# Laying the keys and values of a block compression out by token phase

### Which function is being tuned?

```python
def compress_tokens(t, pos, w1, w2):          # t: (1, 512, 4 groups, 64)
    nc = (s - COMP_BLOCK) // COMP_STRIDE + 1   # (512 - 32) // 16 + 1 = 31 windows
    idx = np.arange(nc)[:, None] * COMP_STRIDE + np.arange(COMP_BLOCK)[None, :]
    blocks = t[:, idx] + pos.astype(t.dtype)[None, None, :, None, :]
    flat = blocks.transpose(0, 1, 3, 2, 4).reshape(b, nc, g, COMP_BLOCK * d)
    return jax.nn.gelu(flat @ w1) @ w2         # w1: 2048 x 256, w2: 256 x 64
...
kc = compress_tokens(k_cmp, cmp_pos[0], cmp_w1[0], cmp_w2[0])
vc = compress_tokens(v_cmp, cmp_pos[1], cmp_w1[1], cmp_w2[1])
```

### What was edited?

`stg`, `dk` and `dv` keep the tokens by phase. Token 16 t + 2 m + q (q is 0 or 1, m is 0 to 7) lies in `stg` in plane q, block m, place t. Each block has 32 tokens and then two columns of the position embedding, so a plane has 8 x 34 = 272 columns. VectorE now writes the embedding into `stg` and takes the four panels through a view that reads every sixteenth token. The copies put plane 0 on the lower and plane 1 on the upper 64 partitions, and a matmul reads 33 neighbouring columns of each group. The parameters hold the embedding in the new order, and some buffers move.

```diff
-          ("dskip", NZ), ("norm_w", NZ), ("c", KD), ("ada_b", 48), ("pos", 32), ("w2", 256), ("cw", 8 * 3)]
+          ("dskip", NZ), ("norm_w", NZ), ("c", KD), ("ada_b", 48), ("pos", 64), ("w2", 256), ("cw", 8 * 3)]
...
-        DW = 544
-        dk = sb("dk", [P, 4, DW], F32, at(48))
-        dv = sb("dv", [P, 4, DW], F32, at(56.5))
+        WIN = 32
+        PW = 8 * (WIN + 2)
+        dk = sb("dk", [P, 4, PW], F32, at(48))
+        dv = sb("dv", [P, 4, PW], F32, at(52.25))
+        stg = sb("stg", [P, 4, 2, PW], F32, at(56.5))
...
-        stg = sb("stg", [P, 4, S], F32, at(115))
...
-                pe.wait_ge(s_pos, 2)
                 pe.wait_ge(s_ev, kv + 1)
                 w1, dup = (w1_k, dk) if kv == 0 else (w1_v, dv)
                 for hh in range(2):
                     for m in range(16):
+                        at_ = (m % 8) * (WIN + 2) + m // 8
                         mm = pe.matmul(bank[kv][:, hh * 132:(hh + 1) * 132], w1[:, m, hh * P:(hh + 1) * P],
-                                       dup[:, :, 2 * m:2 * m + 16 * 32 + 1:16], start=m == 0, stop=m == 15)
+                                       dup[:, :, at_:at_ + WIN + 1], start=m == 0, stop=m == 15)
                 mm.then_inc(s_cm, 1)
...
+                act.wait_ge(s_pos, 2 * kv + 2)
                 act.wait_ge(s_ev, taken(2 * kv + 1))
                 for half in range(2):
                     for a in range(2):
-                        act.dma_start(dup[half * HD:(half + 1) * HD, a:a + 3:2, 0:S - half],
-                                      stg[a * HD:(a + 1) * HD, 2 * kv:2 * kv + 2, half:S]).then_inc(s_dup[kv], 16)
+                        act.dma_start(dup[half * HD:(half + 1) * HD, a:a + 3:2, :],
+                                      stg[a * HD:(a + 1) * HD, 2 * kv:2 * kv + 2, half, :]).then_inc(s_dup[kv], 16)
...
-            for kv, dup in enumerate((dk, dv)):
-                pos = par[:, COL["pos"] + 16 * kv:COL["pos"] + 16 * kv + 16]
-                dve.tensor_copy(dup[:, :, S:DW:2], pos.unsqueeze(1).to_broadcast([P, 4, 16])).then_inc(s_pos, 1)
+            for c in range(V_FIRST):
+                pos = par[:, COL["pos"] + 32 * (c // 2):COL["pos"] + 32 * (c // 2) + 32]
+                to = stg[:, c, :, :].rearrange("p q (m t) -> p q m t", m=8)[:, :, :, WIN:WIN + 2]
+                dve.tensor_copy(to, pos.rearrange("p (q m j) -> p q m j", q=2, m=8)).then_inc(s_pos, 1)
+
+            def by_phase(x):
+
+                return x.rearrange("p (t m q) -> p q m t", m=8, q=2)
 
             def nsa_take(c, b):
                 dve.wait_ge(s_pe, c + 1)
+                if c < V_FIRST:
+                    to = stg[:, c, :, :].rearrange("p q (m t) -> p q m t", m=8)[:, :, :, 0:WIN]
+                    dve.tensor_tensor(to, by_phase(bank[b][:, :]), by_phase(rstd_b[:, :]), ALU.mult)\
+                        .then_inc(s_ev, 1)
+                    return
                 if c == GATES:
                     dst, rows = gt[:, :], 48
-                elif c < V_FIRST:
-                    dst, rows = stg[:, c, :], P
                 elif c in K_PANEL:
```

More of the change, by code:

```diff
@@ L348, in build @@
         ebuf = sb("ebuf", [P, 2, S], F32, at(26))
-        usum = sb("usum", [P, P], F32, at(129.5))
-        after = sb("after", [P, P], F32, at(130))
-        vbuf = [sb("vbuf0", [P, S], F32, where["ssum"]), sb("vbuf1", [P, S], F32, at(127.5)),
+        usum = sb("usum", [P, P], F32, at(129.25))
+        after = sb("after", [P, P], F32, at(129.75))
+        vbuf = [sb("vbuf0", [P, S], F32, where["ssum"]), sb("vbuf1", [P, S], F32, at(127.25)),
                 sb("vbuf2", [P, S], F32, at(124.25)), sb("vbuf3", [P, S], F32, at(120))]
@@ L2481, in pack @@
         + [cols(np.repeat(v["ssd_d"][0], HD)), cols(v["ssd_norm_w"][0]), cols(v["c_2"][0]), cols(v["ada_b_2"][0]),
-           v["nsa_cmp_pos"][0].reshape(2, 16, 2, HD).transpose(2, 3, 0, 1).reshape(P, 32),
+           np.concatenate([v["nsa_cmp_pos"][0].reshape(2, 2, 8, 2, HD).transpose(4, 0, 3, 2, 1).reshape(HD, 64)] * 2),
            v["nsa_cmp_w2"][0].reshape(2, 2, P, HD).transpose(2, 0, 1, 3).reshape(P, 256),
```

### Where does the old version spend its time?

How to read it: one execution, slowest core, us unless ns; L and a number is a source line. 1 busy time by engine, 2 the same in 40 slices (tenths; PEclk the granted TensorE clock), 3 DMA queues, 4 the chain that set the end, 5 groups by cost and what they waited for, 6 DMA issues and landing times.

```text
span 2229.5 us, 29278 instructions
## 1 busy us (share of the span) xinstructions
PE 2155.1 (97%) x11544; PEld 1756.9 (79%) x11544; DVE 1298.9 (58%) x2312; ACT 871.0 (39%) x1532; POOL 132.5 (6%) x148
## 2 busy tenths in 40 slices
PE   7999989999999999998999999999989999999998
PEld 6866668888888888885678888888888888888887
DVE  4267763877766578635763687765465545333324
ACT  4156653544432254426652454442141234222221
POOL 0000000200000110001410200000020011000001
PEclk9999989999999999999999999999999999999999
DMA  8110001232336423230003233227413222232332
GB/s 264 57 47 21 27 12 48 86 104 95 95 123 226 143 74 106 95 95 29 1 1 114 67 107 94 93 89 240 162 53 109 95 76 76 95 95 95 88 92 67
DMA packets 60952, 203.72 MB, mean 91 GB/s; under 512 B 6928, under 2 KB 9488, under 8 KB 60560
## 3 DMA queue, kind: packets, MB, share of 16 engines
q1 hardware_dynamic: 58224, 193.46, 27.1%
q10 hardware_dynamic: 2592, 8.39, 1.2%
HBM read 197.63 MB, written 2.10 MB: 90 GB/s over the span
## 4 chain that ended last, share of the span: by engine, by line
PE 85%; DVE 8%; ACT 4%; issue 1%; POOL 1%; DMA 0%; DVEq 0%; SPq 0%; ACTq 0%
PE bank L722 24%; PE bank L726 24%; PE bank L724 24%; ACT pbuf L1428 1%; PE bank L1113 1%; PE bank L901 1%; DVE pbuf L1982 1%; PE bank L996 1%; DVE wlo L1684 1%; POOL h L626 1%; PE bank L1119 1%; PE bank L950 1%; PE bank L973 1%; ACT whi L1257 1%; DVE xlo L1706 1%
## 5 line engine op out<-in xcount | busy, mean ns | idle before, releaser
L722 PE MATMUL bank<-xhi,whi 128*128 128x512 f32 (+1 forms) x1848 | 709.4, 384 | 25.2 <-DVE xlo L1706 12.0
L726 PE MATMUL bank<-xhi,wlo 128*128 128x512 f32 (+1 forms) x1848 | 701.7, 380 | 0.0
L724 PE MATMUL bank<-xlo,whi 128*128 128x512 f32 (+1 forms) x1848 | 701.6, 380 | 0.0
L1257 ACT ACTIVATE whi<-raw 128x1024 fp32r<-128x1024 f32 (+1 forms) x322 | 334.5, 1040 | 740.4 <-PE bank L726 718.5
L1684 DVE TENSOR_TENSOR wlo<-raw,whi 128x1024 fp32r<-128x1024 f32 (+1 forms) x322 | 391.1, 1215 | 304.5 <-ACT whi L1257 304.0
L722 PEld LDWEIGHTS bank<-xhi,whi 128*128 128x128 f32 x1848 | 349.4, 189 | 100.9 <-DVE xlo L2303 12.4
L726 PEld LDWEIGHTS bank<-xhi,wlo 128*128 128x128 f32 x1848 | 349.3, 189 | 72.6
L724 PEld LDWEIGHTS bank<-xlo,whi 128*128 128x128 f32 x1848 | 349.8, 189 | 70.2
L722 PE MATMUL bank<-hid_hi,whi 128*128 128x512 f32 (+1 forms) x624 | 226.2, 362 | 0.0
L726 PE MATMUL bank<-hid_hi,wlo 128*128 128x512 f32 (+1 forms) x624 | 224.4, 360 | 0.0
L724 PE MATMUL bank<-hid_lo,whi 128*128 128x512 f32 (+1 forms) x624 | 224.2, 359 | 0.0
(11 more groups left out here) (271 smaller groups left out, 2549.2 us busy)
## 6 DMA issues: line engine op xcount, KB each, us to landing
raw<-w SPq DMA_DIRECT2D x298, 512.0 KB, 3.5
ada_w<-w_ada SPq DMA_DIRECT2D x64, 384.0 KB, 4.1
raw<-w SPq DMA_DIRECT2D x24, 384.0 KB, 3.2
h<-xT ACTq DMA_DIRECT2D x8, 256.0 KB, 9.1
w_k<-w_cmp ACTq DMA_DIRECT2D x1, 2048.0 KB, 9.6
w_v<-w_cmp ACTq DMA_DIRECT2D x1, 2048.0 KB, 7.8
out_t<-h SPq DMA_DIRECT2D x16, 128.0 KB, 1.8
dk<-stg ACTq DMA_DIRECT2D x2, 256.0 KB, 6.5
```

The source lines that it names most:

```text
L722: pe.matmul(bk[:, tok], whi[w][:, cols], hi[:, k, tok], start=k == 0, stop=False, skip_group_check=split)
L724: pe.matmul(bk[:, tok], whi[w][:, cols], lo[:, k, tok], start=False, stop=False, skip_group_check=split)
L726: return pe.matmul(bk[:, tok], wlo[w][:, cols], hi[:, k, tok], start=False, stop=last, skip_group_check=split)
L1257: act.activation(whi[g % SLOTS][:, 0:n], raw[g % RAWS][:, 0:n], ACT.Copy).then_inc(s_hi, 1)
```

### How fast was the old version?

| what | before |
| --- | --- |
| time, median of 3 runs | 2230.74 us (2230.22 to 2232.87) |
| the profiled execution: its time, and its span | 2231.27 us, 2229.5 us |
| TensorE (PE) busy | 2155.1 us, 97% of the span |
| VectorE (DVE) busy | 1298.9 us, 58% |
| ScalarE (ACT) busy | 871.0 us, 39% |
| granted TensorE clock, mean | 0.986 |

### What was expected?

The prediction took TensorE to set the pace around the compressions: 13.2 us less from the reads, with 0.3 us allowed for waits, gave 2217.8 us, range 2214.5 to 2224.0 us.

### Faster or slower?

About level: a run takes 0.33% less time than it did.

| what | before | after |
| --- | --- | --- |
| time, median of 7 runs on each side | 2228.23 us (2227.31 to 2232.87) | 2222.25 us (2218.23 to 2224.53) |
| ratio | | 0.9967, 95% interval 0.9956 to 0.9979 |
| the profiled execution: time, and span | 2231.27 us, 2229.5 us | 2223.51 us, 2221.8 us |
| granted TensorE clock, mean | 0.986 | 0.985 |

The account below looks back on a forecast made before the run.

Parts of the forecast that it names:

- The read: Two compressions on TensorE: with runs of 33 neighbours, records about 0.122 us apart in place of 0.225, 13.2 us less.
- VectorE and the copies: Before the compressions: gathering takes, even at twice 686 ns, add 2.7 us on mostly idle VectorE; copies carry half the bytes.
- The step that failed: After the compressions: weights, GELU and later panels must come some 13 us sooner; no large wait seen, 0.3 us allowed.
- The side that it could have ended on: Compressions: unaligned runs no faster, takes four times as long delay weight halves 8.2 us; 2239 us; 0.03 slower by over 0.2%.

### Why was the prediction right in its direction and half right in its sum?

**The main cause.** The kernel is faster because the compression matmuls no longer read one value in sixteen: each compression went from 14.6 to 7.4 us with TensorE as the bound, and with only the columns changed that these matmuls read (of the old layout, so other tokens than the reference asks for) the time fell to 0.9927 of before (0.9912 to 0.9942). It is only half as much faster as that because the change also shifted the large operand buffers by 128 bytes: that shift alone made the kernel before slower, 1.0028 (1.0017 to 1.0038), and with the buffers back at their old address the whole change reaches 0.9935 (0.9923 to 0.9948) in place of 0.9967.

**The read, right and a little undersized.** The forecast took float32 matmuls with neighbouring columns elsewhere in the kernel as the price, and put the compression's records at 0.122 us each in place of 0.225, for 13.2 us. They came to 0.113 us and 14.4 us (2 x (14.6 - 7.4)). The difference is rounding: the eight 128-column records that set the price are listed as 1.1 us, which gave 0.118 us, but by their starts in the trace of the kernel before they follow each other every 0.111 us. The Trainium skill's page "Advanced Engine Details and Errata" says under "SBUF Cachelines" that a line has 16 bytes, and that reads need at least two hits on a line to absorb the latency of the memory. The halving here, from 14.6 to 7.4 us, agrees with that rule, as a step of sixteen float32 values is 64 bytes, one value a line, and 33 neighbours have up to four values on each; no run here tried a step in between.

**VectorE and the copies, right.** The forecast let the gathering takes cost twice the time, on an idle engine. They cost 1070 ns in place of 686, and TensorE had the same 168 records in the 37 us before the compressions. The copies landed sooner, as their halved size promised.

**The step that failed.** The forecast said that it saw "no wait there that would take much of it back", and allowed 0.3 us. There was indeed no new wait; but it looked for waits alone, and priced the moving of buffers, which the diff shows, at nothing. In the two profiled executions the kernel after was 14.3 us ahead behind the compressions and 7.8 us at the last update. Between them the 512-column matmuls of the split weights followed each other after 234.3 and not 233.3 ns, which 6,504 records add up to some 6.5 us. The predicted 2217.8 us is what the change takes without the shift: that kernel measured 2217.78 us, against 2230.77 us for the kernel before in the same runs, 13 us less as against the forecast 12.9. That the two agree so closely is luck: its runs go from 2212.73 to 2219.53 us, its ratio of 0.9935 is 14.5 us, and the reads had given 14.4 and not 13.2. The time with the shift, 2222.25 us, lay inside the range by its width and not by a reason that was given.

**The side that it could have ended on.** The forecast's way to a slower kernel was that short unaligned runs read no faster and that the takes last four times as long: neither happened. The runs of 33, which start at any multiple of 4 bytes, pass a 132-column record every 0.113 us, where 128 columns in one run take 0.111; the takes lasted 1.6 times as long.

### What carries over to other kernels?

Read the moving operand of a matmul by neighbouring columns, and pay for the order once on an engine that idles: here a take 1.6 times as long on VectorE bought a matmul twice as fast on TensorE. When a diff adds a few bytes to an early buffer, everything allocated behind it moves, and in a kernel that is bound by one kind of matmul the count of them in a fixed window, before and after, shows whether that cost something. A lead that shrinks steadily through stretches at full clock, with no new wait, points to such a cost in the commonest instruction; putting the buffers back where they were tells whether their address is the cause.

### What did the runs show of the hardware that was not expected?

The pace of a 512-column matmul depends on where its operands lie: 858 or 859 in 200 us at the old address and after a further 64 or 256 bytes, 855 or 856 after a further 128 bytes, always at full clock with TensorE busy. Among the matmuls of the split weights the 128 bytes cost something only where the shifted buffer is the moving operand. In the four panels of values by token it is loaded as weights instead, and the unmoved weight halves stream: there the 96 records follow each other 233.3 ns apart at the old address and with 128 bytes more alike. With 64 bytes it is the other way: these 96 come at 234.1 ns, and the rest at 233.3. By what in the memory was not shown; the old place and all the others start on a multiple of 32 bytes, so an alignment to 32 bytes doesn't set them apart.

A float32 gather of every sixteenth column from PSUM and from SBUF cost VectorE 1070 ns in place of 686 for 128x512, far less than the twofold that the same step cost TensorE.
